# Weight tiles rounded in two instructions of half the columns, with each subtracting engine released by one of them

## The edit

The rounding of a tile becomes two instructions, each over 1024 columns, and each raises the semaphore `high` by one, so a whole tile counts two. On shared tiles GpSimd now takes the first 1024 columns and waits for the first count; VectorE takes the last 1024 and waits for the second. On the other tiles GpSimd waits for the second count. The skipped overflow experts raise `high` by twice as much.

```diff
--- before.py
+++ after.py
@@ -363,10 +363,10 @@
 
             if engine == "dve" and not shared(c):
                 return
-            cut = TILE // 2 if shared(c) else 0
-            at_ = slice(0, cut) if engine == "dve" else slice(cut, TILE)
+            half = TILE // 2 if shared(c) else TILE
+            at_ = slice(half, TILE) if engine == "dve" else slice(0, half)
             w, h = ring[SPLIT[c] % RING][:, at_], high[c % HIGH][:, at_]
-            eng.wait_ge(sem("high"), c + 1 + RING * g)
+            eng.wait_ge(sem("high"), 2 * c + (1 if engine == "pool" and shared(c) else 2) + 2 * RING * g)
             low = r(ring_r[SPLIT[c] % RING][:, at_])
             eng.tensor_tensor(low, w, h, ALU.subtract).then_inc(sem(f"low_{engine}"), 1)
 
@@ -1209,7 +1209,9 @@
                 act.wait_ge(sem(f"tile_loaded{t % RING}"), 16 * (t // RING + 1) + 16 * g)
                 if c >= HIGH:
                     act.wait_ge(sem("tile_free"), SPLIT[c - HIGH] + 1 + RING * g)
-                nc.scalar.copy(r(high[c % HIGH][:]), ring[t % RING][:]).then_inc(sem("high"), 1)
+                for i in range(2):
+                    half = slice(i * TILE // 2, (i + 1) * TILE // 2)
+                    nc.scalar.copy(r(high[c % HIGH][:, half]), ring[t % RING][:, half]).then_inc(sem("high"), 1)
 
             def make_down_high(d, g=0):
                 act.wait_ge(sem(f"down_loaded{d % RING}"), 16 * (d // RING + 1) + 16 * g)
@@ -1434,7 +1436,7 @@
 
                 def skip():
                     act.drain()
-                    for n, by in (("high", OVER_SLICES), ("down_high", OVER_SLICES), ("gate_act", OVER_SLICES),
+                    for n, by in (("high", 2 * OVER_SLICES), ("down_high", OVER_SLICES), ("gate_act", OVER_SLICES),
                                   ("hid_high", OVER_SLICES), ("x_high", OVER), ("out_taken", OVER)):
                         act.sem_inc(sem(n), by)
                     for p in range(2):
```

## The computation

```python
def swiglu(h, w_gate_up, w_down):
    g, u = jnp.split(h @ w_gate_up, 2, axis=-1)
    return (jax.nn.silu(g) * u) @ w_down
...
    for i in range(DEPTH_2):
        h = rms_norm_2(x, mix_norm_g[i])
        ...
        x = x + mix.astype(x.dtype)
        x = x + swiglu(rms_norm_2(x, ffn_norm_g[i]), ffn_w_gate_up[i], ffn_w_down[i]).astype(x.dtype)
    return rms_norm_2(x, final_norm_g)
```

## Where the time went without the edit

| | |
|---|---|
| time, median of 3 (lowest, highest) | 2779.74 us (2766.6, 2788.76) |
| profiled execution: own span | 2783.9 us |
| TensorE matmul, busy | 2328.6 us, 84% |
| VectorE, busy | 1625.2 us, 58% |
| ScalarE, busy | 1104.4 us, 40% |
| GpSimd, busy | 1323.9 us, 48% |
| chain that ended last, by engine | PE 40%, DVE 5%, POOL 3%, ACT 2% |

### Its profile

How to read it: one execution, slowest core, us unless ns; L and a number is a source line. 1 busy time by engine, 2 the same in 40 slices (tenths; PEclk the granted TensorE clock), 3 DMA queues, 4 the chain that set the end, 5 groups by cost and what they waited for, 6 DMA issues and landing times.

```text
span 2783.9 us, 41385 instructions
## 1 busy us (share of the span) xinstructions
PE 2328.6 (84%) x15250; PEld 1960.5 (70%) x15250; DVE 1625.2 (58%) x2522; ACT 1104.4 (40%) x1581; POOL 1323.9 (48%) x744
## 2 busy tenths in 40 slices
PE   5998777788498767785999997768999799999998
PEld 2864545677385466674868995325899699887998
DVE  3488464477558545674247555996555755523654
ACT  3222533466433435764434442001443344444443
POOL 2320132588442336882654552874565256441553
PEclk7995888899797888997989998668999899999999
DMA  5258602699326037883405441001455244342442
GB/s 228 91 202 322 217 15 91 228 341 344 144 96 252 1 112 268 321 296 133 171 24 199 186 172 71 0 0 52 165 192 189 91 181 182 135 152 91 152 181 91
DMA packets 93047, 443.73 MB, mean 159 GB/s; under 512 B 9088, under 2 KB 25600, under 8 KB 56704
## 3 DMA queue, kind: packets, MB, share of 16 engines
q1 hardware_dynamic: 79104, 390.10, 38.6%
q0 software_dynamic: 8496, 31.99, 3.0%
q10 hardware_dynamic: 5328, 20.04, 1.8%
HBM read 401.20 MB, written 40.89 MB: 159 GB/s over the span
## 4 chain that ended last, share of the span: by engine, by line
PE 40%; DVE 5%; POOL 3%; ACT 2%; DVEq 2%; POOLq 1%; issue 1%; DMA 0%; ACTq 0%
PE bank L657 11%; PE bank L658 11%; PE bank L659 11%; POOL ring_halves L371 2%; PE bank L699 2%; ACT high L1212 1%; PE bank L1123 1%; POOLq L593 1%; DVEq L2179 1%; PE bank L1061 1%; DVE HT L1633 1%; POOLq L598 1%; PE bank L1038 1%; DVE rstd L1618 1%; PE bank L1051 1%
## 5 line engine op out<-in xcount | busy, mean ns | idle before, releaser
L371 POOL TENSOR_TENSOR ring_halves<-ring,high 128x1024 fp32r<-128x1024 f32 (+1 forms) x230 | 814.2, 3541 | 953.9 <-ACT high L1212 953.9
L657 PE MATMUL bank<-ssdb_halves,high 128*128 128x256 f32 (+1 forms) x2080 | 619.6, 298 | 65.8 <-DVE HT_halves L1627 34.8
L658 PE MATMUL bank<-HT_halves,high 128*128 128x256 f32 (+1 forms) x2096 | 627.4, 299 | 0.0
L659 PE MATMUL bank<-ssdb_halves,ring_halves 128*128 128x256 f32 (+1 forms) x2080 | 615.5, 296 | 0.0
L1212 ACT CAST high<-ring 128x2048 fp32r<-128x2048 f32 x230 | 438.0, 1906 | 89.7 <-PE bank L659 89.7
L657 PEld LDWEIGHTS bank<-ssdb_halves,high 128*128 128x128 f32 x2080 | 400.8, 193 | 90.5 <-issue 61.2
L371 DVE TENSOR_TENSOR ring_halves<-ring,high 128x1024 fp32r<-128x1024 f32 x200 | 279.5, 1398 | 248.0 <-ACT high L1212 247.9
L658 PEld LDWEIGHTS bank<-HT_halves,high 128*128 128x128 f32 x2096 | 402.6, 192 | 8.9
L659 PEld LDWEIGHTS bank<-ssdb_halves,ring_halves 128*128 128x128 f32 x2080 | 398.4, 192 | 9.6
L378 DVE TENSOR_TENSOR dring_halves<-dring,dhigh 128x512 fp32r<-128x512 f32 x152 | 309.6, 2037 | 53.1 <-ACT dhigh L1218 53.0
L378 POOL TENSOR_TENSOR dring_halves<-dring,dhigh 128x512 fp32r<-128x512 f32 x152 | 264.5, 1740 | 80.7 <-ACT dhigh L1218 80.6
(11 more groups left out here) (415 smaller groups left out, 4603.3 us busy)
## 6 DMA issues: line engine op xcount, KB each, us to landing
ring<-in_ffn SPq DMA_DIRECT2D x88, 1024.0 KB, 5.4
ring<-in_moe SPq DMA_DIRECT2D x64, 1024.0 KB, 7.3
ring<-in_ada SPq DMA_DIRECT2D x48, 1024.0 KB, 6.9
dring<-in_ffn_down SPq DMA_DIRECT2D x88, 512.0 KB, 3.6
dring<-in_moe_down SPq DMA_DIRECT2D x64, 512.0 KB, 4.6
ring<-in_foxin SPq DMA_DIRECT2D x24, 1024.0 KB, 4.8
ring<-in_win SPq DMA_DIRECT2D x22, 1024.0 KB, 4.8
zs_b<-x_slots POOLq DMA_DIRECT2D x32, 512.0 KB, 8.8
```

What stands on the lines that cost most here:

```text
L371: eng.tensor_tensor(low, w, h, ALU.subtract).then_inc(sem(f"low_{engine}"), 1)
L657: mm(o, a[0], b[0], start=first, stop=last and bool(kw), **kw)
L658: mm(o, a[0], b[1], start=False, stop=last and bool(kw), **kw)
L659: return mm(o, a[1], b[0], start=False, stop=last, **kw)
```

## Timing with the edit

The kernel now needs 2.1% more time.

The changed kernel takes 2840.11 us (2837.6 to 2849.95) against 2784.25 us (2766.6 to 2796.64): a ratio of 1.0209, 95% interval 1.0169 to 1.0249. The profiled executions have spans of 2848.3 us and 2783.9 us, 64.4 us apart. The one of after was the longest of its four (the others took 2837.6 to 2840.27 us); by the medians the change costs 55.9 us.

What follows compares the result with a forecast made beforehand. The prediction took TensorE to set the pace, busy for 84% of the span. It summed -17 us of shorter waits, +6 us in the experts and +1 us on GpSimd-only tiles to -10 us, so 2770 us, range 2750 to 2788.

Steps and rivals of the forecast that it cites:

- TensorE sets the pace and hardly waits in the feed-forwards: Whole kernel: TensorE is busy for 84% of the span and hardly waits in the feed-forward stages; its work is unchanged.
- The splitting costs time only where a tile's low part comes late: Weight tiles: splitting costs time only where the low part comes after TensorE has finished the tile before it.
- Rounding in two halves costs about 2.1 us a tile, 48 us in all, and lies beside the path: ScalarE's rounding: two halves take 0.2 us more per tile, about 48 us over 230 tiles, nearly all beside the path.
- The 1 us put on tiles that GpSimd subtracts alone: Tiles GpSimd subtracts alone: they wait for both halves and start 0.2 us later, about 1 us lost.
- The low part is complete about 0.85 us sooner: Shared tiles: GpSimd begins about 0.85 us earlier, VectorE about 0.2 us later, so the low part completes about 0.85 us sooner.
- VectorE is normally done long before GpSimd's 3.4 us: Shared tiles: VectorE's half normally ends long before GpSimd's 3.4 us, so its 0.2 us later start does not delay the low part.
- 17 us won: Whole kernel: the 0.85 us lead covers most of TensorE's 46 waits for GpSimd's subtraction, 21.8 us in all; 17 us won.
- Both come 0.2 us later in each of 64 slices, 12.8 us at most, and I put 6 us on the path: Experts: VectorE's hidden low part and ScalarE's hidden rounding come 0.2 us later per slice; 6 us lost, 12.8 at most.
- The strongest way to the other side: Experts: ScalarE and VectorE order closes the loop, 0.2 us paid two or three times per slice; about 2800 us, no separate chance.

## Review

### Why the prediction was wrong

It said 2770 us, within 2750 to 2788, with 7% for slower by over 1%; the kernel takes 2840.11 us, 2.1% more than before.

**The main cause.** GpSimd, released by the rounding of the first half, starts about 0.9 us before VectorE, and then VectorE's subtraction stands until GpSimd's has ended: 2.38 us mean instead of 1.40 us, over 200 instructions. In the experts two instructions stand behind VectorE's subtractions in program order, the one that makes the low part of the hidden values and the gate product, and TensorE waits for both (78.9 + 23.0 us, before 36.5 + 13.9 us). The two expert stretches grew from 367.0 to 432.3 us, which is the whole 64.4 us between the profiled spans. Shown by undoing: with GpSimd waiting for both halves, all else kept, the kernel took 2785.22 us against 2782.23 us before; with that wait put back on the expert tiles alone, 2775.47 us; with VectorE given the first half and released by it, 2742.07 us.

The Trainium skill, page "SBUF — State Buffer", section "Who interferes with whom", says that a VectorE instruction with two inputs in SBUF contends with a GpSimd instruction that reads SBUF, and that "Issue order, not op shape, decides who blocks." By that rule the change hands the stall from GpSimd to VectorE, and the traces agree: GpSimd 3.44 us and VectorE 1.23 us when VectorE is ahead by 0.05 us, 2.37 and 2.56 us when GpSimd is ahead by 0.90 us.

**TensorE sets the pace and hardly waits in the feed-forwards.** Right. In 200 us of the first feed-forward TensorE is busy for 195.86 us before and 195.85 us after, although VectorE's subtraction there goes from a median of 1.23 us to 2.75 us. **The splitting costs time only where a tile's low part comes late.** Wrong: in the expert block shown a tile's low part came sooner, and the splitting cost time through the two VectorE instructions behind it.

**Rounding in two halves costs about 2.1 us a tile, 48 us in all, and lies beside the path.** Right in the last point: with the rounding in two and GpSimd waiting for both halves the time is 1.0012 (0.9996 to 1.0027) of the kernel before. The 1 us put on tiles that GpSimd subtracts alone is in that same run, and too small to be told. One half takes 1051 ns, but a pair spans 1.99 to 2.02 us in the traces and not 2.1, as in the trace the second starts before the first has ended, and ScalarE's busy time in roundings rose by 20 us, 438.0 to 458.2 us.

**The low part is complete about 0.85 us sooner.** Right as a number in the expert block shown: from the start of the rounding 5.42 us before (682.37 to 687.79) and 4.58 us after (712.63 to 717.21). But VectorE now ends it, not GpSimd. "VectorE is normally done long before GpSimd's 3.4 us" no longer held: it ended 1.09 us after GpSimd.

**17 us won.** TensorE's wait for GpSimd fell by 14.5 us, from 21.8 to 7.3 us, but 10.2 us of the 21.8 lay in the expert stretches, where longer waits for VectorE took their place. Won outside the experts were 10 us, between the kernel with GpSimd's early start everywhere but on expert tiles (2775.47 us) and the one without any (2785.22 us); only 5.1 us of them show as this wait, 23.3 to 18.2 us.

**The step that failed: "Both come 0.2 us later in each of 64 slices, 12.8 us at most, and I put 6 us on the path."** This term is for the experts, each one block of two slices, where the low part of the hidden values and its rounding stand behind the tile's work in program order. It left VectorE's subtraction as long as it was (1.23 us in the block shown) whenever it starts, and had nothing for GpSimd going ahead of it. In the expert block shown, the hidden low part came 1.35 us later against its release (2.62 us instead of 1.27) and the gate product 2.59 us later (4.62 instead of 2.03), as the down tile's subtraction ahead of it also stood behind GpSimd, 2.75 us instead of 1.50. Of these 3.9 us per block of two slices about 2 us reached the path: 65.3 us over the 32 blocks. A part came with TensorE's granted clock, 0.90 instead of 1.00 in the first expert stretch, where TensorE was busy for 14.1 us more. The block shown grew by 1.90 us, from 12.10 to 14.00, at a clock of 1.00, which is the stall alone; by the estimate from blocks at either clock (147.12 us for ten at 0.78 to 0.88, 14.09 us each for four at 1.00) about 6 us of the 33.6 us that this stretch grew came with the clock. The clock is a consequence here, as it was 1.00 again with GpSimd's head start taken away; why it fell in some blocks and not in others is not shown.

**Why the trace of before could have told it.** Its line on the two subtractions (minimum, median and maximum ns), and one pair in which GpSimd happened to start first:

```profile
L371 POOL TENSOR_TENSOR ring_halves<-ring,high x230: 2354/3431/4852, 49.6 to 2748.3; 128x1024 fp32r<-128x1024 f32 x99, 128x2048 fp32r<-128x2048 f32 x16
L371 DVE TENSOR_TENSOR ring_halves<-ring,high x200: 1211/1226/3440, 434.3 to 2748.3; 128x1024 fp32r<-128x1024 f32 x100
2228.56 2.40 POOL L371 TENSOR_TENSOR ring_halves<-ring,high 128x1024 fp32r<-128x1024 f32 x1 [0.52 <-ACT high L1212]
2228.61 3.44 DVE L371 TENSOR_TENSOR ring_halves<-ring,high 128x1024 fp32r<-128x1024 f32 x1
```

GpSimd's subtraction had a minimum of 2354 ns and a median of 3431 ns, and VectorE's 1226 ns is about the difference. A sum of two durations standing on one engine says here that the other was ahead of it, and a change that turns the order round hands the difference over. In the pair shown GpSimd was 0.05 us ahead, took 2.40 us, and VectorE took 3.44 us: what the change makes the rule had already happened here by chance. The prediction read 3.4 us as GpSimd's own work.

**The strongest way to the other side** was named as the order on ScalarE and VectorE with the 0.2 us paid two or three times per slice, about 2800 us. The order on VectorE did carry it, but what it carried was the stall and not the 0.2 us, and the price was 40 us too low: it was near in its path and wrong in its cause.

### What to carry to other kernels

In this kernel the order of the two engines decided the outcome. When VectorE and GpSimd share an elementwise job on two inputs in SBUF, decide who starts first as part of the design: let the short one go ahead, and put the stall on the engine with nothing urgent behind it. Before an early release, read the minimum and the median of both engines' instructions; where they differ by about the other's duration, a stall may be counted in, the release can move it, and what stands behind it in program order decides what it costs. Here the same halving of the rounding was worth -1.5% with VectorE first and +2.1% with GpSimd first.

### What the runs showed of the hardware

- The hold-up is for the rest of the other's instruction, not a sharing of speed: VectorE starting 0.90 us into a GpSimd subtraction of 2.37 us ended 1.09 us after it, where it takes 1.22 us alone. It works in both directions, and a lead of 0.05 us is enough: with VectorE 0.05 us ahead it took 1.23 us and GpSimd 3.44 us, with GpSimd 0.05 us ahead it took 2.40 us and VectorE 3.44 us, both in the kernel before.
- VectorE's busy time in the first expert stretch was 135.97 us before and 135.50 us after, while the stretch grew by 33.6 us. Busy time counts the stall, so it does not show which instruction it stood in.
- The granted clock of TensorE in that stretch was 1.00 before, 0.90 after and 1.00 in the run without the head start. 1.00 is the level of 2.4 GHz; a mean of 0.90 is time at that level mixed with time at 1.2 GHz. In the block at 0.79 TensorE was busy for 12.85 us, in one at 1.00 for 10.32 us, with 72 matmul records each.
